# Scaling the attention probabilities of the prompt on GpSimd instead of VectorE

## The diff under test

The two scaling operations of each pair go from VectorE's program to GpSimd's, behind the transfers that GpSimd issues. A new semaphore, raised by the reciprocal, releases them. VectorE no longer waits for its own reciprocal. Operands, buffers and the semaphore that TensorE waits on stay.

```diff
+        s_rc = sem("s_rc")
...
                 if br == 0:
                     fc.link(v.tensor_scalar(st[:, 1, :], st[:, 1, :], 1e-30, None, ALU.max))
-                fc.link(v.reciprocal(st[:, 2, :], st[:, 1, :]))
-                for g2 in range(2):
-                    u = 2 * p + g2
-                    c = 24 * (n // 4) + 12 * g2 + 3 * (n % 4) + br
-                    v.tensor_scalar(PB[:, u % 6, 0:w], PB[:, u % 6, 0:w], st[:, 2, g2:g2 + 1],
-                                    G[:, i, c:c + 1], ALU.mult, ALU.mult).then_inc(s_sc, 1)
+                v.reciprocal(st[:, 2, :], st[:, 1, :]).then_inc(s_rc, 1)
...
+            for p in range(NP):
+                n, i, br = PAIRS[p]
+                w = unit_width(br, i)
+                pool.wait_ge(s_rc, p + 1)
+                for g2 in range(2):
+                    u = 2 * p + g2
+                    c = 24 * (n // 4) + 12 * g2 + 3 * (n % 4) + br
+                    g.tensor_scalar(PB[:, u % 6, 0:w], PB[:, u % 6, 0:w], ST[:, p % 4, 2, g2:g2 + 1],
+                                    G[:, i, c:c + 1], ALU.mult, ALU.mult).then_inc(s_sc, 1)
```

## The computation

```python
def masked_softmax(s, mask):
    s = jnp.where(mask, s, MASK_NEG)
    e = jnp.exp(s - jnp.max(s, axis=-1, keepdims=True)) * mask
    return e / jnp.maximum(jnp.sum(e, axis=-1, keepdims=True), 1e-30)
...
    pc = masked_softmax(sc, dist_c >= 0)
    oc = jnp.einsum('bghtj,bjgd->btghd', pc, vc)
...
    g = jax.nn.sigmoid(gates)
    return g[..., 0:1] * oc + g[..., 1:2] * osel + g[..., 2:3] * ow
```

## Where the time went without the edit

| | |
|---|---|
| time, median of 3 | 2611.63 us (2611.59 to 2617.28) |
| the profiled execution's own time | 2606.85 us |
| span of the profile | 2605.1 us |
| TensorE matmul busy in the span | 2373.6 us (91%) |
| VectorE busy | 1267.8 us (49%) |
| ScalarE busy | 637.9 us (24%) |
| GpSimd busy | 234.3 us (9%) |
| first and last start of a scaling | 250.4 and 446.7 us |

### Profiler output for the unedited kernel

The page is one execution under the profiler, slowest core; times in us unless marked ns, Lnnn a source line. Parts: engine busy times, 40 slices in busy tenths (PEclk is TensorE's granted clock), DMA queues, the critical chain, the costliest instruction groups (busy, mean ns, idle before and its releaser), DMA issues.

```text
span 2605.1 us, 30765 instructions
## 1 busy us (share of the span) xinstructions
PE 2373.6 (91%) x11201; PEld 1788.7 (69%) x11201; DVE 1267.8 (49%) x3260; ACT 637.9 (24%) x1463; POOL 234.3 (9%) x459
## 2 busy tenths in 40 slices
PE   6998989778886999999999899888959999999996
PEld 5646555555565888888888574745748888888885
DVE  2003887444316777777522500155057777677223
ACT  1002877433212222222000310122012222220003
POOL 0002000000000222222000000010002222220000
PEclk8997999888997999999999899956969999999998
DMA  7117300978502322222221222130022323232221
GB/s 163 49 32 215 80 2 14 174 126 166 135 3 73 97 68 94 78 85 81 81 81 49 74 65 65 33 97 1 5 73 65 97 65 97 65 97 67 86 75 44
DMA packets 200408, 203.14 MB, mean 78 GB/s; under 512 B 38630, under 2 KB 188718, under 8 KB 199934
## 3 DMA queue, kind: packets, MB, share of 16 engines
q1 hardware_dynamic: 197010, 183.70, 27.0%
q0 software_dynamic: 3248, 17.47, 2.3%
HBM read 192.00 MB, written 17.46 MB: 80 GB/s over the span
## 4 chain that ended last, share of the span: by engine, by line
PE 83%; DVE 7%; DMA 3%; issue 3%; SPq 2%; ACT 2%; DVEq 0%; POOL 0%; ACTq 0%; POOLq 0%
PE PS L1996 47%; PE PS L1920 7%; PE PS L1273 5%; PE PS L1943 4%; PE PS L1296 3%; PE PS L1909 2%; PE PS L570 2%; PE PS L584 2%; DMA arena<-in_cache_nsa_kv 2%; PE PS L602 1%; PE PS L644 1%; DVE RR L2295 1%; DMA ring<-in_w_ffn_up 1%; PE PS L632 1%; PE PS L1266 1%
## 5 line engine op out<-in xcount | busy, mean ns | idle before, releaser
L1996 PE MATMUL PS<-HT,ring 128*128 128x272 f32 x1536 | 376.6, 395 | 16.3 <-DVE HT L2305 16.3
L1996 PEld LDWEIGHTS PS<-HT,ring 128*128 128x128 f32 x1536 | 293.8, 191 | 77.3 <-issue 16.4
L1996 PE MATMUL PS<-arena,ring 128*128 128x272 f32 x1392 | 341.5, 392 | 0.0
L1996 PEld LDWEIGHTS PS<-arena,ring 128*128 128x128 f32 x1392 | 264.5, 190 | 54.5
L2192 ACT ACTIVATE arena<-arena,CB,CW 128x560 f32<-128x560 f32 x128 | 109.3, 854 | 386.3 <-DVE arena L2423 319.6
L1996 PE MATMUL PS<-arena 128*128 128x272 f32 x768 | 191.9, 393 | 0.5 <-DVE arena L2365 0.4
L1996 PE MATMUL PS<-arena,CONST 128*128 128x272 f32 x768 | 191.7, 392 | 0.0
L1920 PE MATMUL PS<-HT,ring 128*128 128x272 f32 x768 | 181.4, 400 | 7.5 <-DVE HT L2305 5.3
L2438 DVE SCALAR_TENSOR_TENSOR arena<-arena,CW 128x560 f32<-128x560 f32 x256 | 187.3, 789 | 0.0
L1920 PEld LDWEIGHTS PS<-HT,ring 128*128 128x128 f32 x768 | 148.8, 194 | 39.7 <-issue 6.5
L1996 PEld LDWEIGHTS PS<-arena 128*128 128x128 f32 x768 | 145.9, 190 | 31.7 <-issue 1.8
(11 more groups left out here) (385 smaller groups left out, 3211.8 us busy)
## 6 DMA issues: line engine op xcount, KB each, us to landing
ring<-in_w_ffn_up SPq DMA_DIRECT2D x64, 1024.0 KB, 8.5
ring<-in_w_ffn_down SPq DMA_DIRECT2D x32, 1024.0 KB, 5.0
arena<-in_cache_nsa_kv SPq DMA_DIRECT2D x64, 256.0 KB, 12.4
ring<-in_cache_nsa_kv SPq DMA_DIRECT2D x128, 128.0 KB, 5.9
ring<-in_w_ml_in SPq DMA_DIRECT2D x12, 1024.0 KB, 5.5
arena<-in_cache_nsa_win SPq DMA_DIRECT2D x16, 512.0 KB, 7.7
out_nsa_win_sample<-in_cache_nsa_win POOLq DMA_DIRECT2D x8, 1016.0 KB, 14.8
ring<-in_w_nsa_in SPq DMA_DIRECT2D x6, 1024.0 KB, 5.4
```

The source lines that it names most:

```text
L1996: last = mm(PS[:, bank, 0:HALF], lhs[:, k, :], rhs(k), start=(first and k == 0), stop=(done and k == 3))
```

## Measured

The kernel now needs 0.57% more time.

The change made the kernel slower by 15.6 us: 2627.24 us (median of 5, 2624.62 to 2633.99) against 2611.63 us (median of 5, 2609.50 to 2617.28), a ratio of 1.0057 with a 95% interval of 1.0037 to 1.0077. The profiled span went from 2605.1 to 2622.8 us, +17.7 us. The last copy of the heads, which closes the stage, starts at 466.9 us instead of 448.9 us, +18.0 us: in these two executions all of the loss lies in the prompt attention.

What follows compares the result with a forecast made beforehand. The prediction took TensorE to bound the prompt attention. It added 24 us for slower scaling, took off perhaps 4 us for a freer VectorE, net about 20 us slower: 2632 us, range 2608 to 2670 us.

Steps and rivals of the forecast that it cites:

- TensorE sets the stage, and its waiting for the scaling is what can be won: Prompt attention: TensorE bounds it; winnable is its idle time, 14.9 us waiting for wide-row scaling, at most a few more.
- A freer VectorE does not shorten the chain: Prompt attention: relieving VectorE after the scaling leaves score matmul, score operation, reciprocal, scaling, turning no shorter where TensorE waits.
- 4 us against the loss for a freer VectorE: Prompt attention: gain from VectorE without the 192 scalings, perhaps 4 us, set against 24 us of loss.
- The reciprocal stood behind the next pair's score operation: VectorE's order in prompt attention: a pair's reciprocal still comes after the next pair's score operation; no separate size given.
- How slow GpSimd is: Scaling on GpSimd: about 0.86 us for 512 columns, 0.3 us over VectorE, likely more with two scalar operands.
- The handover: Passing work between engines for the scaling on GpSimd: estimated at 0.1 us, on top of the slower scaling.
- The sum: Whole kernel: 24 us of loss less perhaps 4 us of gain, net about 20 us slower.
- 40 tight places: Prompt attention, where TensorE waits for a scaling: 0.6 us more at each of some 40, 24 us.

## Review

### Why the prediction was right

**The main cause.** TensorE waits, a few times for each head pair, at the end of a chain: score matmul, score operation of the next pair, reciprocal, scaling, turning. The change put two GpSimd scalings in a row into it (1.53 us together at 512 columns) where one VectorE scaling of 0.56 us had stood, the second one hidden under the turning of the first half. At full TensorE clock the work of a head pair went from 23.98 to 25.27 us, 10.3 us over the eight, out of 15.6 us by which the kernel became slower (2611.63 to 2627.24 us); in the profiled execution the stage also spent more time at the lower clock. Three runs show the cause, each taking one link away. With the GpSimd operations cut to one column, handover unchanged, a head pair took 23.24 us; with the first half of each pair back on VectorE 23.93 us at full clock; with the reciprocal issued ahead of the score operation 23.85 us on average, with GpSimd just as slow.

**TensorE sets the stage, and its waiting for the scaling is what can be won: in the main right.** With the scaling left out the kernel was 24.3 us faster, more than the roughly 17 us of waiting that the profile put down to the scaling; 14.7 us of it is the shorter time of a head pair (22.14 us against 23.98, eight times). What lies beyond is in part that the low-clock stretches went: in the profiled executions the two head pairs of the kernel before that had them took 3.1 us more than at full clock.

**A freer VectorE does not shorten the chain: right.** The prediction still set 4 us against the loss for a freer VectorE; no run shows that term by itself. The change took 66 us of busy time off VectorE between 250 and 449 us, and VectorE's wait for the score matmuls rose from 19.7 to 75.1 us. The reciprocal stood behind the next pair's score operation, as the prediction said. What it didn't say is how much hangs on this order: with the order turned round, the same slow GpSimd scaling gave 2605.83 us, 0.32% under the kernel before. With that order and all scaling on VectorE the kernel was 1.48% slower.

**How slow GpSimd is: right in size.** For 512 columns the estimate from a copy and a memset was 0.86 us; measured, 0.773 us. The handover was estimated at 0.1 us and is 0.09 us. From 31 to 512 columns GpSimd needs (773 - 385) / 481 = 0.81 ns a column; the memset gave 0.86 ns. Here, without a like operation in the trace, a small operation for the fixed part and a long one for the slope were enough.

**The sum: 20 us predicted, 15.6 us measured, made up differently.** The prediction added 0.6 us at each of 40 tight places, where TensorE waits for a scaling, 24 us in all, and took 4 us off. Its price of a place was about right at wide rows. From the end of the reciprocal to the end of the turnings that follow in the chain, 512 columns take 1.74 us before (from 389.07 us) and 2.32 us after (from 402.36 us), 384 columns 1.50 us (from 405.88 us) and 2.00 us (from 394.69 us): 0.58 and 0.50 us more. Its number of places was too high. In the chain of the kernel before, a head pair has only these two places where TensorE waits for a scaling, 16 in all, and they make 1.08 of the 1.29 us. The chain of the change has four (GpSimd's steps in it, from 384.1 to 409.5 us, are 1.11, 0.76, 1.32 and 1.53 us, together 4.72 us; VectorE's scalings before, from 387.5 to 411.5 us, 1.26 us). The head pair did not get longer by that difference of 3.46 us, because TensorE's own steps in the chain (scores, turnings and values) fell from 17.6 to 11.3 us for a head pair at full clock: more of its work now runs beside the chain, the first half's turning among it. Eight times 1.29 us is 10.3 us, half of what was predicted. That the total came within 5 us is thus in part luck: too many places on one side, the time at the lower clock left out on the other.

**What the prediction left out: the clock.** In the profiled executions the time of six head pairs rose by 12.33 us, of which 4.59 us goes with head pairs in which TensorE's granted clock fell to its lower level, 1.2 GHz. The low stretches of the change came after places where TensorE waited: from 310.5 to 314.0 us it had 2.42 us of matmuls, and from 314.0 to 317.5 us the granted clock was 0.50. But other such places (401.5 to 405.0 us, 2.39 us of matmuls) were followed by full clock, so a single wait doesn't foretell it. With the scaling left out, with GpSimd's operations cut to one column, or with the reciprocal issued first, the clock was 1.00 from the first head copy to the last. With one half of each pair back on VectorE it fell in three of six head pairs, which took up to 27.05 us, although a head pair at full clock was as short there as before the change. How large this share is in an average execution stays open: each kernel has one profile.

**A trap in the rows.** The waits of TensorE's matmuls for the scaling did not grow in the profile: 14.9 + 2.8 us before (250 to 447 us), 13.6 + 3.1 us after (250 to 467 us, the longer stage), by the rows of the wide and of the narrow turnings. The waits of its weight loads did: 27.4 + 13.0 us before, 36.2 + 14.7 us after, 10.5 us more. The rows of the wide turnings (L584, after L585) waiting for the scalings (L1038, after L2561), first before, then after:

```profile
PEld PS L584 <- DVE arena L1038: 27.4, 39, 1.3
```

```profile
PEld PS L585 <- POOL arena L2561: 36.2, 76, 1.2
PE PS L585 <- POOL arena L2561: 13.6, 18, 1.1
```

Much of the loss lies inside TensorE's matmul busy time, which for a head pair at full clock and with the same matmuls rose from 21.79 to 22.75 us. One piece of the change shows it (start us, us, what):

```profile
403.28 1.41 PE L585 MATMUL PS<-CONST,arena 128*128 128x128 f32 x8 [1.01 <-POOL arena L2561]
404.02 0.42 PEld L585 LDWEIGHTS PS<-CONST,arena 128*128 128x128 f32 x4 [0.33 <-POOL arena L2561]
```

Eight turnings are one busy piece of 1.41 us, while the chain has the second scaling end at 403.98 us, and the weight loads of the last four start only at 404.02 us. The Trainium skill, in "Perfetto Trace Analysis", section "Tensor Engine Instruction (MATMUL, LD_WEIGHTS)", says that the end of a matmul in the profile is estimated and not observed; the trace agrees, by these 0.96 us of extra busy time for the same work.

### What to carry to other kernels

Before work goes to a slower engine that has room, ask whether TensorE waits for it: there a longer duration lands in the chain, and operations in a row add up (here two on GpSimd, 1.53 us, stood where one on VectorE of 0.56 us had), however idle the engine is. What the freed engine gains can be worth little while the result it hands on still stands behind its next work; reorder its program in the same step, since the order that suits the old split (here 36 us slower if turned round) may not suit the new one. Measure by the interval between two fixed points at one clock level, not by TensorE's busy time or the recorded waits of its matmuls; the waits of its weight loads did show the loss here.

### What the runs showed of the hardware

When GpSimd and VectorE scale from SBUF to SBUF at once, one of them becomes slower. With VectorE scaling the first half of each pair and GpSimd the second, GpSimd took longer for the same shape than the 0.773 us that it needs while VectorE does other work, and VectorE, which starts first (341.22 against 341.28 us at one place), did not (0.543 us before):

```profile
L2564 POOL TENSOR_SCALAR arena<-arena 128x512 f32<-128x512 f32 x16 | 16.7, 1042 | 23.6 <-DVE arena L1035 23.1
```

```profile
L1037 DVE TENSOR_SCALAR arena<-arena 128x512 f32<-128x512 f32 x16 | 8.7, 546 | 0.6
```

In the change itself VectorE lost too: the bias tables, the one wide scaling that it kept, went from 0.480 to 0.600 us on average (16 operations, 1.9 us in all), and took 0.475 us with GpSimd's operations cut to one column, while the score operation, which reads its scores from PSUM, kept its duration at 512 columns (0.687 us before, 0.689 us with the change). The Trainium skill, in "SBUF — State Buffer", section "Who interferes with whom", has the two engines share a pair of ports that the first to start holds for its whole instruction, with `tensor_scalar` among the operations that can take it; the trace agrees, by the 0.27 us that GpSimd lost and VectorE did not.
